# Gate exponentials among the query copies, first coefficients later, and V rows 0 to 7 gathered from step 8

## What was changed

The first two gate exponentials are taken ahead of query copies 8 and 13 instead of after all 16. The two gates are made behind product 20 instead of 12. The coefficients of group 0 are made behind group 5, those of groups 1 and 2 behind group 6, those of 3 and 4 behind group 7, and from group 8 on as before, three groups behind. V rows 0 to 7 are issued at steps 8 to 15 instead of 16 to 23, and rows 0 to 15 each wait for their own query block instead of for blocks 8 and 16.

```diff
+    V_STEP = [PEER_HEADS + i if i < PEER_HEADS else i + V_BEHIND for i in range(SEL)]
     COEF_BEHIND = 3
+    COEFS_AFTER = {5: (0,), 6: (1, 2), 7: (3, 4), **{g: (g - COEF_BEHIND,) for g in range(8, GROUPS)}}
+    EXP_BEFORE = {8: 0, 13: 1}
...
-            i = j - V_BEHIND
-            if i in (0, PEER_HEADS):
-                pool.wait_ge(q_ready, PEER_HEADS + i)
-            if i >= 0 and i in WHOLE:
+            i = V_STEP.index(j) if j in V_STEP else SEL
+            if i in WHOLE:
+                if i < V_RING:
+                    pool.wait_ge(q_ready, i + 1)
                 if i >= V_RING:
                     pool.wait_ge(summed, i - V_RING + 1)
                 gather(v_row(i), v_table, expert[:, i:i + 1], v_loaded[i % V_RING])
...
         for i in range(2 * PEER_HEADS):
+            if i in EXP_BEFORE:
+                gate_exp(EXP_BEFORE[i])
             act.wait_ge(q_ready, i + 1)
...
-        for i in range(2):
-            gate_exp(i)
         for g in range(GROUPS):
             activate(g)
...
-            if g >= COEF_BEHIND:
-                diagonals(g - COEF_BEHIND)
+            for ready in COEFS_AFTER.get(g, ()):
+                diagonals(ready)
...
-            if j == COEF_BEHIND * GROUP:
+            if j == 5 * GROUP:
                 gates(0)
                 gates(1)
...
-            if k % GROUP == GROUP - 1 and g >= COEF_BEHIND:
-                coefs(g - COEF_BEHIND)
+            if k % GROUP == GROUP - 1:
+                for ready in COEFS_AFTER.get(g, ()):
+                    coefs(ready)
```

More of the change, by code:

```diff
@@ L1230, in scalar, with gate_exp @@
                 take_turned(1)
+        def gate_exp(i):
+            act.wait_ge(best_ready, i + 1)
+            act.activation(gate_e[:, i, :], best[:, i, :], ACT.Exp, bias=neg_best[:, i:i + 1],
+                           accum_out=gate_sum[:, i:i + 1]).then_inc(gate_e_ready, 1)
         roots(FFN)
         for i in range(2 * PEER_HEADS):
+            if i in EXP_BEFORE:
+                gate_exp(EXP_BEFORE[i])
             act.wait_ge(q_ready, i + 1)
@@ L1240, in scalar @@
                 act.mul(scores[:, j // 2, j % 2, :], s_out[j % 2], rstd[:, FFN, 0:1]).then_inc(scores_ready, 1)
[L1242 to L1245, removed]
         def activate(g):
```

## The computation

```python
def peer(xn, w_query, sub_keys, expert_u, expert_v):
    q = (xt @ w_query).reshape(T, PEER_HEADS, 2, PEER_HALF)
    scores = jnp.einsum('thcd,ckd->thck', q, sub_keys,
                        preferred_element_type=jnp.float32)
    top_s, top_i = lax.top_k(scores, K)
    cand_s = (top_s[:, :, 0, :, None] + top_s[:, :, 1, None, :]).reshape(T, PEER_HEADS, K * K)
    cand_i = (top_i[:, :, 0, :, None] * PEER_N_KEYS + top_i[:, :, 1, None, :]).reshape(T, PEER_HEADS, K * K)
    best_s, best_pos = lax.top_k(cand_s, K)
    expert_idx = jnp.take_along_axis(cand_i, best_pos, axis=-1)
    gates = jax.nn.softmax(best_s, axis=-1)
...
        u = jnp.take(expert_u, ic, axis=0)
        vv = jnp.take(expert_v, ic, axis=0)
        act = jax.nn.gelu(jnp.einsum('cd,chkd->chk', xc, u, preferred_element_type=jnp.float32),
                          approximate=False)
        coef = (gc * act).astype(xc.dtype)
        return jnp.einsum('chk,chkd->cd', coef, vv)
```

## The kernel as it stood

| What | Value |
|---|---|
| Time, median of 3 (range) | 658.14 us (657.53 to 662.15) |
| The profiled execution's own time | 654.0 us |
| Its span on the slowest core | 651.9 us |
| Spans of the eight cores | 641.9 to 651.9 us |
| VectorE busy | 363.5 us (56%) |
| TensorE matmuls busy | 489.8 us (75%) |
| ScalarE busy | 178.2 us (27%) |
| GpSimd busy | 303.0 us (46%) |
| Software DMA queue (the gathers) | 134.23 MB, 62.8% of 16 engines' span |
| Hardware DMA queue (weights, input) | 37.93 MB, 19.1% |

### Profiler output for the unedited kernel

How to read it: one execution, slowest core, us unless ns; L and a number is a source line. 1 busy time by engine, 2 the same in 40 slices (tenths; PEclk the granted TensorE clock), 3 DMA queues, 4 the chain that set the end, 5 groups by cost and what they waited for, 6 DMA issues and landing times.

```text
span 651.9 us, 5957 instructions; the slowest of 8 cores (641.9 to 651.9 us)
## 1 busy us (share of the span) xinstructions
PE 489.8 (75%) x1898; PEld 295.9 (45%) x1898; DVE 363.5 (56%) x827; ACT 178.2 (27%) x387; POOL 303.0 (46%) x283
## 2 busy tenths in 40 slices
PE   6998999999996547791958765385667476666894
PEld 4997888777866545340323221132222132222363
DVE  4555557676438742964747545454745553333883
ACT  5655244153421103230112130031121030012614
POOL 0000451000006471777666688378588478666430
PEclk8999999999999688797778899989899977888998
DMA  8978110199877985999999999999999999999840
GB/s 235 316 226 253 57 46 6 30 287 303 275 238 236 324 268 189 285 334 324 330 335 324 340 333 322 343 324 325 332 324 314 331 325 323 327 323 328 294 141 32
DMA packets 49470, 172.73 MB, mean 265 GB/s; under 512 B 6008, under 2 KB 7304, under 8 KB 49440
## 3 DMA queue, kind: packets, MB, share of 16 engines
q0 software_dynamic: 37008, 134.23, 62.8%
q1 hardware_dynamic: 12288, 37.93, 19.1%
q10 hardware_dynamic: 144, 0.20, 0.1%
HBM read 171.74 MB, written 0.52 MB: 264 GB/s over the span
## 4 chain that ended last, share of the span: by engine, by line
PE 31%; DMA 20%; issue 14%; POOL 11%; DVE 5%; another core or an unknown queue 5%; ACT 1%; ACTq 0%; DVEq 0%
PE y L1567 8%; DMA u_rows<-in_expert_u,expert 8%; DMA w_out_then_query<-in_expert_v,expert 6%; POOL u_rows L1173 5%; DMA u_rows_high<-in_expert_u,expert 4%; POOL w_out_then_query L1173 3%; PE y L1530 2%; POOL w_query L1173 2%; PE small L955 2%; PE wide L1530 2%; DMA w_out_then_query<-in_expert_v,expert_half 2%; POOL u_rows_high L1173 1%; DVE product L1432 1%; PE wide L102 1%
## 5 line engine op out<-in xcount | busy, mean ns | idle before, releaser
L1173 POOL DMA_INDIRECT u_rows<-in_expert_u,expert x104 | 113.3, 1090 | 154.8 <-DVE expert L1343 84.7
L1432 DVE SCALAR_TENSOR_TENSOR product<-u_rows,xn 128x1024 bf16<-128x1024 f32 x104 | 126.1, 1229 | 103.0 <-issue 64.0
L1567 PE MATMUL y<-w_query,diag 128*128 128x512 f32 x244 | 132.7, 692 | 67.2 <-issue 33.8
L1567 PE MATMUL y<-w_out_then_query,diag 128*128 128x512 f32 x236 | 119.3, 634 | 53.9 <-issue 24.6
L1567 PEld LDWEIGHTS y<-w_query,diag 128*128 128x128 f32 x244 | 50.1, 217 | 148.6 <-issue 118.0
L1567 PEld LDWEIGHTS y<-w_out_then_query,diag 128*128 128x128 f32 x236 | 43.2, 199 | 129.6 <-issue 122.7
L1173 POOL DMA_INDIRECT w_query<-in_expert_v,expert x63 | 68.3, 1084 | 21.4 <-issue 16.7
L1173 POOL DMA_INDIRECT w_out_then_query<-in_expert_v,expert x56 | 56.4, 1007 | 22.4 <-issue 13.8
L1250 ACT ACTIVATE gelu<-dot 128x4 f32<-128x4 f32 x32 | 6.3, 203 | 209.4 <-DVE product L1432 141.1
L1258 ACT ACTIVATE diag<-ident,coef 128x128 f32<-128x128 f32 x122 | 40.0, 389 | 79.9 <-remote 39.1
L1432 DVE SCALAR_TENSOR_TENSOR product<-u_rows_high,xn 128x1024 bf16<-128x1024 f32 x24 | 29.2, 1232 | 24.1 <-DMA u_rows_high<-in_expert_u,expert 14.1
(11 more groups left out here) (299 smaller groups left out, 896.4 us busy)
## 6 DMA issues: line engine op xcount, KB each, us to landing
mix_xt<-in_x_t SPq DMA_DIRECT2D x8, 512.0 KB, 7.4
piece_raw<-in_w_q SPq DMA_DIRECT2D x8, 512.0 KB, 10.8
w_out_then_query<-in_w_out SPq DMA_DIRECT2D x1, 4096.0 KB, 16.5
w_query<-in_w_query SPq DMA_DIRECT2D x2, 2048.0 KB, 29.4
w_gate<-in_w_ple_gate SPq DMA_DIRECT2D x1, 4096.0 KB, 16.2
w_out_then_query<-in_w_query SPq DMA_DIRECT2D x8, 512.0 KB, 6.4
mix_x<-in_x SPq DMA_DIRECT2D x7, 512.0 KB, 8.2
piece_raw<-in_w_v SPq DMA_DIRECT2D x8, 388.0 KB, 7.3
```

Of the source, the lines that this page charges most:

```text
L1173: pool.indirect_dma_start(out=rows, out_offset=None, in_=table, in_offset=bass.IndirectOffsetOnAxis(ap=index, axis=0)).then_inc(arrived, 16)
L1432: dve.scalar_tensor_tensor(out=product[:, j % 2, :], in0=u_row(j), scalar=1.0, in1=xn[:], op0=ALU.mult, op1=ALU.mult, accum_out=dot[:, j:j ...
L1567: return pe.matmul(y[:, n, :], diag[:, BY_TENSOR.index(j) % DIAGS, :], v_row(j)[:, halves[n]], start=(j == rows[0]), stop=(j == rows[-1]))
```

## Expected

The prediction took the DMA engines to bound the kernel from first U gather to last V row: 9.8 us of idle time less about 1.7 us for holes left, so 658.1 - 8.1 = 650.0 us, range 645 to 657 us.

## On the chip

The edit saved 1.0% of the run time.

| What | Before | After |
|---|---|---|
| Time, median | 658.74 us (4 runs) | 653.39 us (4 runs, 652.32 to 655.72) |
| Ratio after/before, 95% interval | | 0.9896 (0.9854 to 0.9939) |
| The profiled execution's own time | 654.0 us | 655.7 us |
| Its span on the slowest core | 651.9 us (core 3) | 653.6 us (core 3) |
| VectorE busy | 363.5 us | 363.4 us |

The change makes the kernel 5.4 us faster by the medians, 0.8%. The ratio on record says 1.0%, about 6.9 us; "no change" (1.0) lies outside its interval, and both values lie inside it. On every chip some executions run slower, with a lower clock on one half of the chip: ratios, and means of the cores' spans, leave them out, while every median holds all executions. The profiled execution after is the slowest of its four, so the two profiles show where idle time went, but not the gain.

A forecast was written before the change was run, and what follows sets the result against it.

The forecast's parts named there:

- the main mechanism: VectorE stands 21.6 us behind product 12, GpSimd can free no U buffer, and the DMA engines idle 9.8 us in all.
- 21.5 us in two waits: GpSimd waits 13.2 us and 8.2 us for U buffers, both put down to VectorE's 21.6 us stand behind product 12.
- Both holes will be filled: DMA idle time between 220 and 270 us, 9.8 us in all, nearly all filled, about 1.7 us left.
- The gain should reach the end: Stage DMA-bound to its end, tail's order unchanged: 9.8 us less about 1.7 us, so 8.1 us gained at the end.
- The eight V rows fill the first wait: In GpSimd's first wait, eight V rows put 4 MB, or about 13 us at 330 GB/s.
- A table load where ScalarE idles anyway: Amid the score copies, an added table load of 1.28 us, at a place where ScalarE idles anyway.
- The strongest other side: Eight V rows delay query blocks by up to 13 us, GpSimd held up: about 662 us; no chance of its own given.

## Review

### Why the prediction was right, and where it was off

The forecast was 650.0 us from 658.1 us (a ratio of 0.988), range 645 to 657; measured were 653.39 us and a ratio of 0.9896 (0.9854 to 0.9939). The direction held, and so did the main mechanism; the gain of 8.1 us was forecast half as large again as the medians' 5.4 us, though it lies within the interval.

**The main cause.** VectorE stood 21.6 us behind product 12, waiting for gate exponentials that came after the last score copy; so no U buffer came free, GpSimd stood still for 13.2 us, and the DMA engines of the two slowest cores ran dry. These two are the late cores: their last score copy came at 254 us, that of the others by 243 us. With the gates made behind product 20 and the first coefficients later, and nothing else changed, the kernel took 648.44 us against 654.91 us on the same chip, a ratio of 0.9888 (0.9819 to 0.9958). By the middle of the interval that is the gain of the whole change (0.9896, and 0.9891 on another chip), though the interval leaves 0.7% open. The late cores of that chip (5 and 7) idled their DMA engines 7.2 and 9.4 us between 200 and 300 us, against 12.6 and 14.0 us before, and their spans became 4.8 and 5.7 us shorter. Gates and coefficients were moved together; how much each of them does wasn't measured.

**"21.5 us in two waits", both put down to VectorE's stop behind product 12: right for the second alone.** Core 3 before, GpSimd's two waits and VectorE's, in the timeline; the bracket is the idle time ahead of the instruction:

```profile
228.37 1.17 POOL L1173 DMA_INDIRECT u_rows<-in_expert_u,expert  x1 [8.24 <-DVE product L1432]
258.48 1.68 POOL L1173 DMA_INDIRECT u_rows<-in_expert_u,expert  x1 [13.24 <-DVE product L1432]
...
256.30 0.17 DVE L1393 RECIPROCAL gate_inv<-gate_sum 128x1 f32<-128x1 f32 x1 [21.61 <-ACT gate_e L1244]
```

The first wait ends at 228.4 us, before VectorE's stop begins at 234.7 us. From 216.8 to 226.4 us VectorE was picking the experts of a later head, between the sixth product and the seventh. So 2.2 us of the 9.8 us of idle DMA time had another cause, and moving the gates left that hole open: with everything but the early V rows changed, the DMA share of a late core from 220 to 230 us was 0.67. The early V rows fill it.

**"Both holes will be filled": right.** On the slowest core 9.8 us of idle DMA time became 0.7 us; the forecast left 1.7 us. With both kernels on one chip, a late core's idle time from 240 to 270 us went from 11.4 to 1.0 us.

**"The gain should reach the end", 8.1 us: mis-sized, 5.4 us measured.** The forecast took one core's hole for the kernel's. Only two of the eight cores had the large hole (spans 650.1 and 651.9 us); the next slowest core, without it, ended at 647.3 us. So in that execution the late cores could gain no more than 4.6 us before another core set the time. On two other chips, moving the gates and coefficients alone, and the whole change, made the slowest core's span 6.7 and 7.3 us shorter, but the mean of all eight cores only 0.4 and 2.8 us: the two late cores ended 5 to 9 us earlier, and three of their four neighbours 3 to 5 us later. Most of the gain is such an evening-out. One reason is seen in the traces: a hole is worth less than its length to a pair of cores. While core 1 moved 15 GB/s, its neighbour core 0 moved 415 instead of about 327, so about a quarter of the missing bytes went to the neighbour (88 of 327, an estimate). And some of it came back at the end: from 610 to 615 us core 1 moved 388 GB/s, while core 0 had almost done and moved 242. How these divide the missing 2.7 us wasn't measured. Nor is it certain that so much is missing: 2.7 us is no more than the interval's half width, and on one other chip the whole change took 654.11 us against 661.8 us, 7.7 us less.

**"The eight V rows fill the first wait", counted as 2.2 us: filled, but worth little.** With the V rows moved alone the share near 225 us rose to 0.99, yet the kernel took 654.66 us against 654.92 us; VectorE still stood 13.8 us behind product 12, and the late core's DMA share from 250 to 260 us was 0.16. With the rest of the change in place they may be worth 0.4% (0.9891 with them, 0.9933 without); the intervals overlap, so that stays open.

**"A table load where ScalarE idles anyway": no cost was seen, and no gain from the exponentials' move either.** With them back behind the score copies, and all else as in the change, the ratio was 0.9908 (0.9873 to 0.9944), against 0.9891 (0.986 to 0.9922) for the whole change on that chip.

**The strongest other side, 662 us because the V rows delay the query blocks: the time did not come; the delay stays open.** Between the first two traces the slowest core's last score copy moved from 254 to 269 us. On one chip it came just as late without the early V rows, at 266.8 and 270.9 us on the late cores, against 263.4 and 268.6 us with them. On another chip it came at 254.2 and 256.1 us with only gates and coefficients moved, and at 268.9 and 264.5 us with the whole change. What delays the copies isn't shown. But the delay opened no hole, as VectorE no longer waits for them behind product 12: the slowest core idled its DMA engines 3.7 us between 200 and 300 us with the change, and 12.5 us before.

**A false trail.** The first two traces showed 325.4 and 321.3 GB/s from 300 to 600 us, as if filled holes cost rate. With both kernels on one chip it was 327.2 and 326.5; the unchanged kernel had 328.9 on another, and three changed kernels on a third had 321.4 to 321.9. The rate differed from chip to chip, and not from kernel to kernel on one chip. What set the first two traces apart isn't shown, as their chips aren't on record.

### What to carry to other kernels

An engine that frees buffers should not wait for something that it could use later: look at what it does between two frees, and move each use of a slow producer behind the work that frees the next buffers. Where a time is that of the slowest of several cores, look at all cores' windows and spans before a hole is counted in full: the gain ends where the next core's time stands, and cores that share bandwidth may only change places. When an engine waits twice, read what its releaser was doing each time, as the two waits may have two causes. And compare transfer rates only between runs of one chip.

### What was not expected of the hardware

The windows view shows two cores sharing: in the first trace of the kernel before, a core whose neighbour moved 15 GB/s or less moved 410 to 419 GB/s, and in all traces the cores moved 321 to 329 GB/s on average when all of them streamed. The Trainium skill (HBM Reference, section Specifications (TRN2)) says that "The two NeuronCores of a domain share its bandwidth", with about 425 GB/s for a core alone and a share of about 358 GB/s when both stream. That trace agrees on the first within 4%; for the second the cores here had 321 to 329 GB/s, so the measurement decides for these gathers.

The late cores are late because ScalarE and TensorE stand still amid the query blocks for something that the trace can't name. ScalarE's waits before, 199 to 260 us, on core 3 and then on core 5:

```profile
ACT query L1236 <- remote: 28.0, 4, 11.4
ACT scores L1240 <- remote: 6.9, 2, 3.5
...
ACT query L1236 <- PE y L1530: 8.1, 6, 1.4
```

Core 3 loses 34.9 us to it, core 5 (the last row) nothing: its waits are for TensorE. In each of the eleven traces such waits fall on the four cores of one half of the chip (0 to 3 in five traces, 4 to 7 in six), and the four cores of the other half have none. They begin behind the first gathers. Instruction loads that queue among the gathers would be one reason, but nothing was run to test it, and the count of packets doesn't speak for it: from 200 to 300 us core 5 before has as many packets on the instruction queues, five, as core 3. So the cause of the late cores stays open, and with it why they are 1 and 3 on one chip and 5 and 7 on another.
